# Which cores fetch their expert rows in pieces: none on the core of 4 blocks, another range of slots on two others

**Profile.** One profiled execution on the slowest core, in us unless ns is written; L12 is line 12 of the kernel. 1 busy time (PEld: TensorE's weight loads), 2 busy tenths in 40 slices (PEclk: granted clock), 3 DMA queues, 4 the chain that ended last, 5 costly groups with the idle time before them and its releaser, 6 DMA issues.

```text
span 633.6 us, 5332 instructions; the slowest of 8 cores (605.4 to 633.6 us)
## 1 busy us (share of the span) xinstructions
PE 457.9 (72%) x1574; PEld 256.0 (40%) x1574; DVE 321.5 (51%) x786; ACT 212.3 (34%) x562; POOL 360.0 (57%) x307
## 2 busy tenths in 40 slices
PE   1899979988996977577773964874956555557575
PEld 1689878754856442242232413321522122112121
DVE  1969505544228857655555454455446543333334
ACT  3416632243321443423422241442324224222224
POOL 1717375100004336787774777776878778787730
PEclk9989989898999799999896999799999999999988
DMA  6973233540198999999999899999999999999995
GB/s 158 318 270 100 67 99 100 210 188 1 37 409 312 337 342 323 326 330 341 335 327 332 239 305 321 301 318 312 288 299 323 297 320 311 298 322 313 287 323 196
DMA packets 41471, 168.46 MB, mean 266 GB/s; under 512 B 5456, under 2 KB 5968, under 8 KB 36944
## 3 DMA queue, kind: packets, MB, share of 16 engines
q0 software_dynamic: 33792, 134.23, 65.8%
q1 hardware_dynamic: 7488, 33.45, 15.6%
q10 hardware_dynamic: 144, 0.26, 0.1%
HBM read 167.40 MB, written 0.52 MB: 265 GB/s over the span
## 4 chain that ended last, share of the span: by engine, by line
PE 31%; POOL 27%; issue 15%; DMA 13%; ACT 5%; DVE 4%; another core or an unknown queue 3%; ACTq 1%; DVEq 0%; POOLq 0%
POOL UV L2104 18%; PE PS L611 8%; PE PS L1075 7%; POOL UV L2101 7%; DMA UV<-uv,IDX 6%; DMA UV<-uv,ROW 6%; PE PS L635 4%; PE PS L623 2%; PE PS L694 2%; PE PS L714 2%; POOL UV L2107 2%; PE PS L651 1%; PE PS L1054 1%; DMA UV<-uv,HALF 1%
## 5 line engine op out<-in xcount | busy, mean ns | idle before, releaser
L1075 PE MATMUL PS<-UV,DIAG 128*128 128x512 f32 x510 | 257.1, 639 | 116.2 <-issue 67.2
L1971 DVE SCALAR_TENSOR_TENSOR JUNK<-UV,N 128x1024 f32<-128x1024 f32 x128 | 156.9, 1226 | 203.2 <-DMA UV<-uv,HALF 113.4
L2104 POOL DMA_INDIRECT UV<-uv,HALF x169 | 191.1, 1131 | 60.9 <-issue 49.1
L1075 PEld LDWEIGHTS PS<-UV,DIAG 128*128 128x128 f32 x510 | 94.1, 199 | 276.0 <-issue 191.1
L1417 ACT ACTIVATE GELU<-DOT 128x1 f32<-128x1 f32 x128 | 25.7, 201 | 208.7 <-issue 117.1
L2101 POOL DMA_INDIRECT UV<-uv,ROW x66 | 78.4, 1189 | 20.1 <-issue 20.1
L2107 POOL DMA_INDIRECT UV<-uv,IDX x25 | 28.0, 1121 | 92.7 <-DVE IDX L1903 63.4
L2026 POOL TENSOR_TENSOR WL<-WRAW,WH 128x512 fp32r<-128x512 f32 x32 | 45.0, 1439 | 52.8 <-ACT WH L1111 52.8
L1425 ACT ACTIVATE DIAG<-consts,COEF 128x128 f32<-128x128 f32 x128 | 51.4, 401 | 20.0 <-PE PS L1075 9.5
L1420 ACT ACTIVATE COEF<-GELU,GW 128x1 f32<-128x1 f32 x128 | 37.7, 294 | 4.3
L1054 PEld LDWEIGHTS PS<-HWT,WQ_MIXED 128*128 128x128 f32 x224 | 26.1, 193 | 2.8 <-issue 2.8
(11 more groups left out here) (203 smaller groups left out, 552.7 us busy)
## 6 DMA issues: line engine op xcount, KB each, us to landing
WRAW<-w_in SPq DMA_DIRECT2D x18, 512.0 KB, 4.0
WQ_MIXED<-w_q SPq DMA_DIRECT2D x4, 2048.0 KB, 11.1
WO_MIXED<-w_out SPq DMA_DIRECT2D x2, 2048.0 KB, 9.5
UV<-uv,HALF POOLq DMA_INDIRECT x169
WQ_MIXED<-w_in SPq DMA_DIRECT2D x2, 1024.0 KB, 11.4
WDQ_MIXED<-w_in SPq DMA_DIRECT2D x2, 1024.0 KB, 15.6
XFLAT<-x_t SPq DMA_DIRECT2D x3, 512.0 KB, 8.4
UV<-uv,ROW POOLq DMA_INDIRECT x66
```

The source lines that it names most:

```text
L1075: mm = pe.matmul(bank(2 + i), DIAG[n % 4][:, :], UV[n % RING][:, D + i * 512:D + (i + 1) * 512], start=False, stop=n == SLOTS - 1 - i)
L1971: dve.scalar_tensor_tensor(out=JUNK[n % 2][:, :], in0=UV[n % RING][:, 0:D], scalar=1.0, in1=N2[:, :], op0=ALU.mult, op1=ALU.mult, accum_ou ...
L2104: pool.indirect_dma_start(UV[n % RING][:, a * 512:(a + 2) * 512], None, single, bass.IndirectOffsetOnAxis(ap=HALF[:, a // 2, n:n + 1], axi ...
```

**Timings so far.**

| what | us |
|---|---|
| time, median of 3 runs | 630.67 |
| lowest and highest of them | 629.94, 655.63 |
| the profiled execution | 635.46 |
| its span (slowest core) | 633.6 |
| span of the first core to end | 605.4 |

**Reference program.**

```python
def one_block(xb):                      # 128 tokens
    ...                                 # query, two top-16, top-16 of the sums
    g = jax.nn.softmax(top_s.astype(jnp.float32), axis=-1).astype(xb.dtype)
    ue = u[idx]
    act = jax.nn.gelu(jnp.einsum('thkd,td->thk', ue, xb))
    ve = v[idx]
    return jnp.einsum('thk,thkd->td', g * act, ve)
```

**Patch.**

`PACE` has no entry for 4 blocks any more, so that core takes the default, one piece for every slot. For 3 blocks the pieces (8 in 3 slots) end at slot 106 and not at 120. For 1 block the pieces (15 in 4 slots) run from slot 60 to slot 125 and not from 64 to 119. The cores of 2, 5, 6, 7 and 8 blocks run the same instructions as before.

```diff
-PACE = {1: (64, 120, 15, 4), 2: (50, 120, 25, 8), 3: (32, 120, 8, 3), 4: (19, 120, 7, 3)}
+PACE = {1: (60, 126, 15, 4), 2: (50, 120, 25, 8), 3: (32, 106, 8, 3)}
```

**Estimate beforehand.** Transfers set the pace: cores 6 and 7 share 660 GB/s, so core 7, 6.7 MB behind, ends last at 638 to 641 us against 633.6. With the profiled run some 4 us above the median, the forecast was 638 us, range 630 to 645.

**After the run.** The edit cost 1.1% of the run time.

| | before | after |
|---|---|---|
| median, us | 630.55 | 638.62 |
| lowest, us | 629.94 | 634.97 |
| ratio after / before | | 1.0106, 95% interval 1.0072 to 1.014 |
| span of the profiled run, us | 633.6 (core 6) | 636.8 (core 0) |

The account below looks back on a forecast made before the run.

Parts of the forecast that it names:

- the others do not set the end: Cores besides 6 and 7: core 0's ten more slots in pieces, about 2 us longer each, move it from 605.4 to about 627.
- The end passes from core 6 to core 7: Last core to finish: core 7 instead of core 6, at 638 to 641 us of span against 633.6.
- The two share 660 GB/s evenly: Cores 6 and 7, 250 to 600 us: one supply of 660 GB/s; without pieces both run at 330, not 311 and 349.
- The early stretch: 200 to 250 us, core 6 mostly without pieces: cores 6 and 7 moved 332 and 328 GB/s, read as the same 660.
- Core 6 20 us earlier: Core of 4 blocks without pieces: gains 19 GB/s over 350 us, 6.7 MB, so ends about 20 us before its 633.6.
- Core 7 at 638 to 641: Core of 5 blocks: falls 6.7 MB behind, wins back 1 to 2 MB, ends at 638 to 641 us instead of 629.7.
- Core 4 near 620: Core 4 loses 14 slots of pieces and ends near 620 us instead of 628.9.

**Why the prediction was right in its number and wrong in its core.**

**The main cause.** The time rose from 630.6 to 638.6 us because core 0, the core of 1 block, which usually ended about 10 us before the last core (at 618.8 against 627.6 us in the median on one chip, 616.6 against 628.9 on another), was given ten more slots in pieces and now ends last, at 636.8 us. With the range of that core put back alone the kernel took 632.8 us and that core ended at 613.9; with that range alone changed it took 638.1 in the fastest of its four executions, and that core ended at 636.3. GpSimd needs about 1.25 us for each issue of a piece, 3.75 of them are a slot, and the ten slots cost core 0 22.9 us over the same kernel with the old range, and 17.5 where its range alone was changed. Without that range the change would still have been slower, by 0.6%: core 7 then ends last, at 631 us.

**The predicted time** was 638 us, slower within 2%, and 638.62 was measured. The number came out by luck: core 7 was to end at 638 to 641 us and ended at 631, and core 0 was to end at about 627 and ended at 636.8.

**The step that failed** is "the others do not set the end", by which core 0 would come to about 627 us. Its increment was good: ten slots at about 2 us, against the 17.5 to 22.9 us measured. What was off is the base. The forecast added 22 to the 605.4 us of the one profiled execution, and in 21 other executions of the same kernel core 0 ended between 609.1 and 622.8 us, in the median at 618.8 on one chip and 616.6 on another. 605.4 was the earliest of all. Had the sum begun at 617, it would have given 639 for core 0.

**"The end passes from core 6 to core 7"** rested on the same single profile. Core 6 ended there at 633.6 us, and between 614.1 and 628.3 in the 21 others, where it was last three times and core 7 thirteen times. Core 7 mostly set the end already, so a later core 7 cost time at once.

**"The two share 660 GB/s evenly"** was half right. Even they are: 338 and 339 GB/s without pieces. But the sum is not the same with and without them: 659 GB/s before (666 in another profile with the same instructions on both cores), 669 with every slot of core 6 in halves, and 676 to 678 in the five profiles without pieces on core 6. The early stretch could not tell: from 200 to 250 us the pair moved 332 and 328 GB/s before and 331 and 328 after, core 6 was mostly fetching whole rows in it in both kernels, and core 7 issued its first row only at 229.9 us. The HBM Reference of the Trainium skill, in its section Specifications (TRN2), gives about 716 GB/s for a pair of cores, about 358 for each when both stream, and about 425 for a core alone. The traces agree in kind (even shares, a common ceiling, core 1 at 421 GB/s beside a core 0 with 206 from 320 to 550 us before) and put this kernel's pair at 677.

**Core 6 20 us earlier** was right as a difference: without its pieces alone it ended at 602.9 us in the median, 19.6 us earlier than with them. It was to end at about 614, and ended at 604.6 in the profile after, since 633.6 was a late draw.

**Core 7 at 638 to 641** was too late. It was to lose 19 GB/s and be 9 to 12 us later. It lost 9 (348 to 339), rose to 401 once core 6 had stopped fetching, and was 5.2 us later in the median with the entries of 3 and 4 blocks changed (625.8 to 631.0) and 8.4 us later with that of 4 blocks alone. On the other chip it was 3.2 and 2.4 us later in the two kernels that had these entries and only one end of core 0's range changed (628.9 to 632.1 and 631.3). Without core 0 it would have set the end at 631 to 634 us and made the kernel slower by 0.5% to 0.9%.

**Core 4 near 620** was right: 618.0 us in the median of the changed kernel, 626.8 in that of the kernel before. Nothing came of it, as core 4 was not last afterwards either way.

**What to carry to other kernels.**

Where cores end within 5% of each other, the time is the maximum of several, and each core wants a base of its own, taken over several executions: the spans of one profile are one draw each, and a core may be off by more than 10 us from its usual end. A core that is held back to leave supply to its neighbour has a limited slack; add what the change costs it to its usual end before calling it harmless, and stop while it is still ahead of the others. Do not take it that what a core held back by pieces gives up goes to its neighbour in full: here the pair moved 677 GB/s with whole rows and 659 to 666 with one of them in pieces.

**What the runs showed of the hardware that was not expected.**

Core 0 has pauses that the program does not ask for. In the profiled run after, TensorE's 32 small products of one group of queries (no waits inside) look like this, as start, us, engine, line, operation, operands, count and idle time before:

```profile
334.38 3.94 PE L1054 MATMUL PS<-HWT,WQ 128*128 128x128 f32 x24
340.47 0.27 PE L1054 MATMUL PS<-HWT,WQ 128*128 128x128 f32 x1 [2.15 <-issue]
343.27 0.27 PE L1054 MATMUL PS<-HWT,WQ 128*128 128x128 f32 x1 [2.53 <-issue]
346.76 0.37 PE L1054 MATMUL PS<-HWT,WQ 128*128 128x128 f32 x1 [3.23 <-issue]
348.87 0.37 PE L1054 MATMUL PS<-HWT,WQ 128*128 128x128 f32 x1 [1.73 <-issue]
...
370.67 1.19 PE L1063 MATMUL PS<-SUB,QT 128*128 128x128 f32 x4 [10.24 <-ACT QT L1404]
```

In the profiled run before the same group is whole:

```profile
329.90 4.67 PE L1054 MATMUL PS<-HWT,WQ 128*128 128x128 f32 x32
335.13 0.68 PE L1063 MATMUL PS<-SUB,QT 128*128 128x128 f32 x4 [0.55 <-ACT QT L1404]
```

From 340 to 360 us TensorE started one product every 2.1 to 3.5 us. ScalarE, then GpSimd and VectorE, stood idle with it. Their first instructions behind the pause, with the idle time before them in brackets:

```profile
370.16 0.37 ACT L1404 COPY QT<-PS 128x256 f32<-128x256 f32 x1 [39.40 <-remote]
375.59 0.94 POOL L2104 DMA_INDIRECT UV<-uv,HALF  x1 [9.36 <-PE PS L1075]
382.66 1.23 DVE L1971 SCALAR_TENSOR_TENSOR JUNK<-UV,N 128x1024 f32<-128x1024 f32 x1 [11.93 <-DMA UV<-uv,ROW]
```

ScalarE sat idle for 39.4 us. No buffer came free in that time, so GpSimd had none to fill for 9.4 us, VectorE waited 11.9 us for the next row, and one slot took 13.2 us. ScalarE sat idle for 33 to 39 us at this place in six of the eight profiles of this case. Of the four with the old range of core 0, the three with the pause have core 0 at 614.1 to 615.1 us, and the one without it, that of the kernel before, has it at 605.4, with no slot over 7.5 us. The other one without it (the range from slot 60 to 119) has core 0 at 616.4, the earliest of its ten executions. So the pause goes with an end about 9 us later. What causes it was not tried: core 0 fetches quarter rows at this place in all eight profiles, those without the pause too.
